# Attention units of two heads in a hybrid attention and MoE step, and one output norm for all tiles

**Trace summary.** How to read it: one execution, slowest core, us unless ns; L and a number is a source line. 1 busy time by engine, 2 the same in 40 slices (tenths; PEclk the granted TensorE clock), 3 DMA queues, 4 the chain that set the end, 5 groups by cost and what they waited for, 6 DMA issues and landing times.

```text
span 1709.4 us, 38137 instructions
## 1 busy us (share of the span) xinstructions
PE 1532.8 (90%) x15840; PEld 727.0 (43%) x15840; DVE 782.5 (46%) x1771; ACT 231.5 (14%) x560; POOL 274.7 (16%) x392
## 2 busy tenths in 40 slices
PE   2998889778998399999999999999999999999944
PEld 2664654455655333433434433333333333333312
DVE  1459998443335633534424335325325335335327
ACT  2141214534322100000000000000000000000101
POOL 1023202200020011121121211211211211211231
PEclk8798999765698599999999999999999999999957
DMA  9235547400074679999999999999999999997983
GB/s 350 89 115 206 197 149 236 92 1 7 1 283 165 272 280 416 420 419 419 420 419 419 420 419 419 419 419 420 419 419 420 418 420 419 419 419 328 366 283 150
DMA packets 88801, 528.70 MB, mean 309 GB/s; under 512 B 20522, under 2 KB 25788, under 8 KB 63404
## 3 DMA queue, kind: packets, MB, share of 16 engines
q1 hardware_dynamic: 55848, 466.51, 66.7%
q0 software_dynamic: 26320, 52.64, 9.4%
q10 hardware_dynamic: 6580, 8.84, 1.6%
HBM read 499.91 MB, written 27.89 MB: 309 GB/s over the span
## 4 chain that ended last, share of the span: by engine, by line
PE 64%; DMA 24%; DVE 5%; ACT 3%; issue 2%; POOL 1%; ACTq 1%; SPq 0%; DVEq 0%; POOLq 0%
PE psum L1687 22%; DMA down_w<-in_w_down 20%; PE psum L1694 19%; PE psum L1517 5%; PE psum L1655 3%; PE psum L1621 2%; PE psum L1525 2%; PE psum L1636 2%; DMA front_ring<-in_w_in 1%; PE psum L1629 1%; PE psum L1496 1%; PE psum L1742 1%; DMA raw_ring<-in_b_mod 1%; PE psum L1470 1%; PE psum L1609 1%
## 5 line engine op out<-in xcount | busy, mean ns | idle before, releaser
L1694 PE MATMUL psum<-down_w,expert_work 128*32 128x256 f32 x6208 | 348.7, 382 | 22.6 <-DMA down_w<-in_w_down 22.0
L1687 PE MATMUL psum<-gu_even,expert_work 128*32 128x512 f32 x3136 | 341.7, 595 | 10.2 <-DVE expert_work L1186 8.9
L1687 PE MATMUL psum<-gu_odd,expert_work 128*32 128x512 f32 x3072 | 332.6, 592 | 0.0
L1191 DVE TENSOR_TENSOR expert_work<-psum,expert_work 128x512 f32<-128x512 f32 x97 | 64.3, 663 | 504.1 <-PE psum L1687 504.1
L1694 PEld LDWEIGHTS psum<-down_w,expert_work 128*32 128x32 f32 x6208 | 200.9, 110 | 184.0 <-issue 32.2
L1687 PEld LDWEIGHTS psum<-gu_even,expert_work 128*32 128x32 f32 x3136 | 103.1, 110 | 238.5 <-issue 233.9
L1433 POOL DMA_DIRECT2D ys_dram<-expert_work x97 | 70.2, 724 | 821.9 <-DVE expert_work L1206 812.6
L1687 PEld LDWEIGHTS psum<-gu_odd,expert_work 128*32 128x32 f32 x3072 | 101.2, 110 | 221.5 <-issue 218.8
L796 ACT ACTIVATE expert_work<-expert_work 128x256 f32<-128x256 f32 x97 | 40.4, 417 | 982.6 <-DVE expert_work L1193 982.6
L1517 PE MATMUL psum<-front_ring,work 128*128 128x512 f32 (+2 forms) x320 | 115.9, 523 | 0.0
L1427 POOL DMA_INDIRECT expert_work<-h_dram,keep x100 | 98.5, 985 | 49.6 <-POOL keep L1423 26.5
(11 more groups left out here) (311 smaller groups left out, 1250.9 us busy)
## 6 DMA issues: line engine op xcount, KB each, us to landing
gu_even<-in_w_gate_up SPq DMA_DIRECT2D x68, 2048.0 KB, 21.8
down_w<-in_w_down SPq DMA_DIRECT2D x66, 2048.0 KB, 18.8
gu_odd<-in_w_gate_up SPq DMA_DIRECT2D x64, 2048.0 KB, 22.7
front_ring<-in_w_mod SPq DMA_DIRECT2D x12, 2048.0 KB
ys_dram<-expert_work POOLq DMA_DIRECT2D x97, 128.0 KB, 14.8
front_ring<-in_w_in SPq DMA_DIRECT2D x4, 2048.0 KB
front_ring<-in_w_mod_final SPq DMA_DIRECT2D x4, 2048.0 KB
front_ring<-in_w_out SPq DMA_DIRECT2D x2, 2048.0 KB
```

The source lines that it names most:

```text
L1191: v.tensor_tensor(gu_s[g_], psum[:, g_, :], bias_b[:, 0:2 * QW], ALU.add).then_inc(gu_added, 1)
L1687: last = mm(psum[GT * u:GT * u + GT, g_, :], lhsT=xT[:, g_, k, :], rhs=w[:, :, u * QW:(u + 1) * QW], start=(k == 0), stop=(k == KD - 1))
L1694: last = mm(down_sum(g_)[GT * u:GT * u + GT, :], lhsT=actT[g_][:, k, :], rhs=dn_slot(c)[:, k % 4, u * QW:(u + 1) * QW], start=(k == 0), st ...
```

**Starting point.**

- Median of 3 runs: 1709.5 us (1708.84 to 1710.19)
- Profiled execution, its own time: 1711.11 us
- Its span in the trace: 1709.4 us
- PE busy: 1532.8 us (90%)
- DVE busy: 782.5 us (46%)
- ACT busy: 231.5 us (14%)
- POOL busy: 274.7 us (16%)
- HBM: 309 GB/s over the span

**Computes.**

```python
qa, ka, va, qi, ki, wi, qg, kg, vg, gg, rg = project_mixer_inputs(h, w_in, ...)
# group A: 8 query heads, 2 key groups, head dim 64; an indexer selects the keys
logits = einsum('bqgrd,bqkgd->bqgrk', qh, k_sel) * hd ** -0.5      # masked by chunk
p = softmax(logits)
oa = einsum('bqgrk,bqkgd->bqgrd', p, v_sel)
# group B: gated linear attention (GLA), 4 heads, dk 64, dv 128, chunks of 64
ob = scores @ vf + (qf * exp(bcum)) @ state                        # state carried on
ob = rms_norm(ob, g_out) * silu(rg)                                # per head
x = x + gt1 * (concat([oa, ob]) @ w_out)
h = modulate(rms_norm(x, g_ffn), sh2, sc2)
x = x + gt2 * moe_ffn(h)                                           # top 4 of 32 experts
y = final_norm(x)
```

**Change tried.** A unit of the prompt's attention is now two heads, head h of key group 0 and head h of key group 1 (h from 0 to 3). Both lie in one transposed block of queries, on partitions 0 to 63 and 64 to 127. Their scores go to the two banks of one group, their maxima and exponentials are made one after the other, and up to eight blocks of probabilities are transposed into one group and copied at once. The values product takes only the 64 columns of each head's own key group, where it took all 128 of both groups, and both heads' results are scaled by one instruction. The second buffer of turned probabilities takes the place of an indexer tile that is done with.

In the linear attention, `go` now leaves its sum in the place of the values (`vg`), and only the squares are summed in that step, in a column block for each tile. Variance, root, inverse root and the scaling are made once for all five tiles, at the values products (2, 1) and (2, 2) of tile 2. Two GLA steps follow each unit throughout.

```diff
-UNITS = [(SAMPLE, 0), (SAMPLE, 1)] + [(t, h) for t in range(4) for h in range(NH)]
+PAIRS = NH // 2
+UNITS = [(SAMPLE, 0), (SAMPLE, 1)] + [(t, h) for t in range(4) for h in range(PAIRS)]
+NORM_VAR, NORM_USE = ("pv", 2, 1), ("pv", 2, 2)
...
-        pace = 2 if u < 4 else 1
-        s += gla[:pace]
-        gla = gla[pace:]
+        s += gla[:2]
+        gla = gla[2:]
...
-        pT = [at.take(512), at.take(512)]
+        pT = [at.take(1024), qi_flat]
...
                 elif kind == "gi":
                     filled(act_e, j)
-                    act_e.wait_ge(o_done, t)
+                    act_e.wait_ge(o_sum, t)
...
                 elif kind == "go":
                     act_e.wait_ge(o_sum, t + 1)
                     for h in range(NBH):
-                        order(sc.activation(gT2[0:R, 0:DV], ot[0:R, h * DV:(h + 1) * DV], ACT.Square,
-                                            accum_out=ss4[0:R, h:h + 1]))
+                        order(sc.activation(gT2[0:R, 0:DV], vg[0:R, t, h * DV:(h + 1) * DV], ACT.Square,
+                                            accum_out=ss4[0:R, NBH * t + h:NBH * t + h + 1]))
                     note(act_e, o_sq)
-                    act_e.wait_ge(o_var, t + 1)
-                    sc.activation(rr4[0:R, :], vv4[0:R, :], ACT.Sqrt).then_inc(o_sqrt, 1)
...
+                if s == NORM_VAR:
+                    act_e.wait_ge(o_var, 1)
+                    sc.activation(rr4, vv4, ACT.Sqrt).then_inc(o_sqrt, 1)
...
+            def gla_norm(s):
+                if s == NORM_VAR:
+                    dve.wait_ge(o_sq, T)
+                    v.tensor_scalar(vv4, ss4, 1.0 / DV, EPS, ALU.mult, ALU.add).then_inc(o_var, 1)
+                if s == NORM_USE:
+                    dve.wait_ge(o_sqrt, 1)
+                    inv_sqrt(r4, rr4, vv4, slice(0, T * NBH), P, r24)
+                    dve.wait_ge(raw_used, 3 * T)
+                    for t in range(T):
+                        R = ROWS[t]
+                        for h in range(NBH):
+                            g = rg[0:R, t, h * DV:(h + 1) * DV]
+                            ins = v.scalar_tensor_tensor(out=g, in0=vg[0:R, t, h * DV:(h + 1) * DV],
+                                                         scalar=r4[0:R, NBH * t + h:NBH * t + h + 1], in1=g,
+                                                         op0=ALU.mult, op1=ALU.mult)
+                        ins.then_inc(o_done, 1)
...
-                    order(v.tensor_tensor(ot[0:R, :], ot[0:R, :], bank(j)[0:R, :], ALU.add))
+                    order(v.tensor_tensor(vg[0:R, t, :], ot[0:R, :], bank(j)[0:R, :], ALU.add))
                     note(dve, done)
                     note(dve, o_sum)
-                    dve.wait_ge(o_sq, t + 1)
-                    v.tensor_scalar(vv4[0:R, :], ss4[0:R, :], 1.0 / DV, EPS, ALU.mult, ALU.add).then_inc(o_var, 1)
-                    dve.wait_ge(o_sqrt, t + 1)
-                    inv_sqrt(r3, rr4, vv4, slice(0, 4), R)
-                    dve.wait_ge(raw_used, 3 * T)
-                    for h in range(NBH):
-                        g = rg[0:R, t, h * DV:(h + 1) * DV]
-                        ins = v.scalar_tensor_tensor(out=g, in0=ot[0:R, h * DV:(h + 1) * DV],
-                                                     scalar=r3[0:R, h:h + 1], in1=g, op0=ALU.mult, op1=ALU.mult)
-                    ins.then_inc(o_done, 1)
...
+                    if t != SAMPLE:
+                        r2_ = rinv[:, 2 * (u % 4):2 * (u % 4) + 2]
+                        order(v.reciprocal(r2_, ars[:, 2 * (u % 4):2 * (u % 4) + 2]))
+                        v.tensor_tensor(catA[0:R, t, :].rearrange("p (g r d) -> p g r d", g=2, r=PAIRS)[:, :, h, :],
+                                        bank(j)[0:R, 0:2 * HD].rearrange("p (g d) -> p g d", g=2),
+                                        r2_[0:R].unsqueeze(2).to_broadcast([R, 2, HD]), ALU.mult).then_inc(done, 1)
+                        gla_norm(s)
+                        continue
...
-                    turned_p, val = (pTs[s[2]][0], Vs) if t == SAMPLE else (pT[u % 2], va)
-                    for x in range(nb):
-                        last = mm(bank(j)[:, 0:P], lhsT=turned_p[:, x * P:(x + 1) * P], rhs=val[:, x, :],
-                                  start=(x == 0), stop=(x == nb - 1 and t != SAMPLE))
+                    if t != SAMPLE:
+                        for g_ in range(2):
+                            for x in range(nb):
+                                last = mm(bank(j)[:, HD * g_:HD * g_ + HD],
+                                          lhsT=pT[u % 2][:, (g_ * nb + x) * P:(g_ * nb + x + 1) * P],
+                                          rhs=va[:, x, HD * g_:HD * g_ + HD], start=(x == 0), stop=(x == nb - 1))
```

More of the change, by code:

```diff
@@ L58 @@
 ORDER = [SAMPLE, 0, 1, 2, 3]
-UNITS = [(SAMPLE, 0), (SAMPLE, 1)] + [(t, h) for t in range(4) for h in range(NH)]
-LAST = [NH - 1] * 4 + [1]
+PAIRS = NH // 2
+UNITS = [(SAMPLE, 0), (SAMPLE, 1)] + [(t, h) for t in range(4) for h in range(PAIRS)]
+LAST = [PAIRS - 1] * 4 + [1]
+NORM_VAR, NORM_USE = ("pv", 2, 1), ("pv", 2, 2)
 UNIT = {x: u for u, x in enumerate(UNITS)}
@@ L284, in build @@
         graw = [kiTs[:, 0:512], kiTs[:, 512:1024]]
-        pTs = [(qiT.rearrange("p k n -> p (k n)")[:, 0:1024], kiT[:, 0:P]), (kiTs[:, 0:1024], kiT[:, P:2 * P])]
+        qi_flat = qiT.rearrange("p k n -> p (k n)")[:, 0:1024]
+        pTs = [(qi_flat, kiT[:, 0:P]), (kiTs[:, 0:1024], kiT[:, P:2 * P])]
         qaTs = csg
         osum = [cc[:, 0:64], cc[:, 64:128]]
-        pT = [at.take(512), at.take(512)]
+        pT = [at.take(1024), qi_flat]
         amx = at.take(16)
@@ L337, in build @@
         ss, vv, rr, r2, r3 = (sm.take(8) for _ in range(5))
-        ss4, vv4, rr4 = (sm.take(4) for _ in range(3))
         cgt, thr8, ngate = sm.take(1), sm.take(8), sm.take(1)
@@ L345, in build @@
         f1, f2, f3, f4, f5, f6, f7 = (sm.take(nR) for _ in range(7))
+        ss4, vv4, rr4, r4, r24 = f1, f2, f3, f4, f5
         negm = sm.take(16)
@@ L760, in _ @@
                     u = UNIT[s[1:]]
-                    n = -(-NKEYS[t] // P)
+                    n = 2 * (-(-NKEYS[t] // P))
                     filled(act_e, j)
-                    if u >= 4:
-                        filled(act_e, JOB[("pv", *UNITS[u - 2])])
-                    sc.activation(pT[u % 2][:, 0:n * R], bank(j)[:, 0:n * R], ACT.Copy).then_inc(done, 1)
+                    filled(act_e, JOB[("pv", *UNITS[u - 2])])
+                    sc.activation(pT[u % 2][:, 0:n * R], group(j)[:, 0:n * R], ACT.Copy).then_inc(done, 1)
                 elif kind == "catT":
@@ L790, in _ @@
                         in_sbuf(act_e, ("pv", *UNITS[u - 4]))
-                    sc.activation(prob[u % 3][:, 0:n], prob[u % 3][:, 0:n], ACT.Exp, bias=negm[:, u % 3:u % 3 + 1],
-                                  accum_out=ars[:, u % 4:u % 4 + 1]).then_inc(probs_made, 1)
+                    if t == SAMPLE:
+                        spans = [(0, n)]
+                    else:
+                        spans = [(CW * x, CW * x + n) for x in range(2)]
+                    for x, (lo_, hi_) in enumerate(spans):
+                        ins = sc.activation(prob[u % 3][:, lo_:hi_], prob[u % 3][:, lo_:hi_], ACT.Exp,
+                                            bias=negm[:, 2 * (u % 3) + x:2 * (u % 3) + x + 1],
+                                            accum_out=ars[:, 2 * (u % 4) + x:2 * (u % 4) + x + 1])
+                    ins.then_inc(probs_made, 1)
+                if s == NORM_VAR:
+                    act_e.wait_ge(o_var, 1)
+                    sc.activation(rr4, vv4, ACT.Sqrt).then_inc(o_sqrt, 1)
             def gate_sigmoid(n, g_):
@@ L839, in _, with inv_sqrt @@
             v = nc.vector
-            def inv_sqrt(out, root, var, n, rows):
+            def inv_sqrt(out, root, var, n, rows, spare=r2):
                 o, r, x = out[0:rows, n], root[0:rows, n], var[0:rows, n]
                 order(v.reciprocal(o, r))
-                tmp = r2[0:rows, 0:o.shape[1]]
+                tmp = spare[0:rows, 0:o.shape[1]]
                 order(v.tensor_tensor(tmp, o, o, ALU.mult))
@@ L849, in inv_sqrt @@
                 order(v.tensor_tensor(o, o, tmp, ALU.mult))
+            order(v.memset(ss4, 1.0))
             v.memset(ss, 1.0).then_inc(ss_clear, 1)
@@ L1048, in _ @@
                         dve.wait_ge(mask_spread, 1)
+                    m0 = amx[:, 2 * (u % 3):2 * (u % 3) + 1]
+                    if t != SAMPLE:
+                        for x in range(2):
+                            order(v.tensor_tensor_reduce(out=prob[u % 3][:, CW * x:CW * x + n], in0=bank(j, x)[:, 0:n],
+                                                         in1=score[t][:, 0:n], scale=HD ** -0.5, scalar=NEG,
+                                                         op0=ALU.add, op1=ALU.max,
+                                                         accum_out=amx[:, 2 * (u % 3) + x:2 * (u % 3) + x + 1]))
+                        note(dve, done)
```

(43 more changed lines are left out.)

**Outcome.** The kernel now needs 3.5% less time.

The changed kernel takes 1650.5 us (median of 4 runs, 1645.0 to 1652.2), the kernel before 1709.2 us: the ratio is 0.965, interval 0.963 to 0.968. Outside the attention nothing moved: from the first transposes for the output product to the end of the span it was 1234.5 us before (474.87 to 1709.4) and 1235.6 us after (412.78 to 1648.4). So all of the gain lies between about 318 us and those transposes: 156.8 us before (318.06 to 474.87), 94.6 us after (318.18 to 412.78).

What follows compares the result with a forecast made beforehand. The prediction took TensorE to set the pace of the attention stage, waiting 18.8 us for VectorE. From 1709.5 us it took 17 us of waits and 7 us of clock: about 1686 us, range 1662 to 1699.

Steps and rivals of the forecast that it cites:

- That TensorE sets the pace of the attention, and all gain there reaches the end: Attention stage: TensorE is busy for most of it, its waits lie on the chain, and the experts' loads await its end.
- 17 of 18.8 us of waiting for VectorE gained: Output norm of the linear attention in each tile: TensorE waits 18.8 us for VectorE, about 17 us of it gained.
- Nearly nothing for the narrow values product: Values products: weights' turn seems to bound them, 214 ns a record at 128 columns, 225 ns for router records of 32.
- No term for the scores: Score products in the attention: the sum 1709.5 - 17 - 7 counts only waits and clock, nothing for them.
- 7 us for the clock, because it would rise without the standstills: Attention: without five standstills the clock may rise earlier; 14 us of TensorE work at the upper level gives 7 us.
- A clock that stays up from the start: Attention: if the clock stays up from the sample's units on, some 50 us come off, giving 1660 us.
- The one late norm, with 20 scalings in a block, hides behind the work of a pair: Tile 2: one late round trip hides behind a pair of heads' TensorE work, about 7 us at the lower clock.
- the block gives back part of the gain: Slow case: norms of all tiles, 20 scalings in one block, give back part of what the waits gained; 1717 us.
- The strongest way to the slow side: Products of 64 columns keep the clock at 1.2 GHz through the attention, doubling its last 19 us; with the block, 1717 us.

**Why the prediction was right in direction and wrong in size.**

The forecast was 1686 us, 1662 to 1699; the kernel takes 1650.5 us, where it took 1709.2 us before.

**The main cause.** Two things of the change act, and the granted clock multiplies both. First, a unit now holds one head of each key group, on different halves of TensorE's rows, and their score products (queries times keys) run at the same time: at full clock two heads with 512 keys take 1.08 us, where one took 1.05 us. With the two heads of a unit taken from the same key group, and all else as changed, the kernel took 1678.5 us: this is the largest part, 28 of the 59 us (27 by the ratios to the kernel before). Second, the norm of the linear attention no longer stops VectorE, and TensorE behind it, in each tile. With the norm moved alone the kernel took 1687.9 us, 1.2% or 20 us less than before. With the norm put back into each tile and the pairs kept, it took 1673.3 us, 23 us more than the changed kernel (25 by the ratios). Taken one after the other, by the ratios 0.988, 0.981 and 0.965 to the kernel before, the norm alone gives 20 us, pairs without the overlap (two heads of one key group, with all else that the pairs bring) 13 us more, and the overlap 27 us more. What within the pairs is worth the 13 us was not isolated. Under all of it lies the clock: its mean in the attention went from 0.60 to 0.81, which by length times clock makes, as an estimate, 33 to 41 of the stage's 62 us. That the clock is a cause and not only a companion is shown by the kernel before with 24.7 us of useless matmuls put into its waits: it took 1685.2 us, with a clock of 0.84 in the stage.

**That TensorE sets the pace of the attention, and all gain there reaches the end: right.** The stage lost 62 us, and the span 61 us.

**17 of 18.8 us of waiting for VectorE gained: right for VectorE, but not all of it was kept.** Those waits fell from 18.8 to 1.7 us. But waits for copies on ScalarE grew from 1.9 to 8.8 us, so that all waiting fell by 10 us only. What taking the norm out is worth in time is 20 to 25 us, since the clock comes with it.

**Nearly nothing for the narrow values product: right.** With all 128 columns in the pairs the kernel took 1645.2 us, which can't be told from 1650.5, and the stage took 94.7 us against 94.6. At full clock a record took 110 ns with 64 columns and 112 ns with 128. The Trainium skill, in "TensorE: Matmul & The Clock Gate", section "LDWEIGHTS (loading the stationary operand)", says that the time of a weight load goes by the columns of the weights; both forms here load 128, and the trace agrees in that both take the same time.

**No term for the scores: the step that failed.** The prediction's sum held the waits and the clock, and nothing for the values product. It had no term for the score products, whose count and sizes were unchanged. The diff shows the two heads on partitions 0 to 63 and 64 to 127, and the profile before had the price: one head 2.00 us at half clock with 512 keys. At half clock and with 384 keys, a pair took 1.65 us in the run with the norm in each tile, one head 1.58 us before. By the rows of before, all prompt scores were 8 x (0.72 + 1.15 + 1.58 + 2.00) = 44 us at half clock, and half of that, 22 us at half clock or 11 at full, was to be had (an estimate). With the clock that came with it, the overlap was worth 27 to 28 us. The Trainium skill, in "TensorE: Matmul & The Clock Gate", section "Part 3: Packing small matmuls — row/col tiling", says that matmuls on different row groups of the array run concurrently; the trace agrees, 1.08 us for four records against 1.05 us for two.

**7 us for the clock, because it would rise without the standstills: far too small, and only half of its reason holds.** The effect is 33 to 41 us by the estimate above; in the sum this is the term that was missed by most, and part of it came with the overlap of the scores. A clock that stays up from the start was named, at 1660 us, and left outside the range; the kernel came in below that with a mean clock of only 0.81, since the overlap of the scores was in neither figure. Filled in its waits with matmuls on the whole array, the old kernel had 0.84. But with the norm moved alone, and with pairs within one key group, TensorE was busy for 10.00 of 10 us and the clock stayed at 0.50, from 350 to 420 and from 350 to 430 us. In both, the clock was 1.00 from 344 to 348 us and fell between 348 and 350 us, behind a short stop: TensorE had been busy for 1.3 and 1.4 of the 2 us before. The Trainium skill, in "TensorE: Matmul & The Clock Gate", section "Part 1: The HAM clock gate (the "warmup" mystery)", says that the gate goes by how busy TensorE has recently been; busy by the profile's records was not enough here, and the measurement decides. The kind of product does not decide it alone either: single heads on one half of the rows, one after the other, ran at a clock of 1.00 for 30 us (410 to 440 us) behind the last block of the added matmuls, and in the kernel before the clock rose at about 461 us amid the same work. So either level can last for tens of microseconds of the same kind of work. What lifts the clock at one moment and not at another was not isolated.

**The one late norm, with 20 scalings in a block, hides behind the work of a pair: wrong.** The block holds VectorE for 5.3 us from 388.78 us on. At full clock a pair of tile 2 goes by in 3.2 us (the values products of two neighbouring pairs began at 378.87 and 382.09 us), and behind the block's start the clock was 0.63 from 390 to 400 us and 0.52 from 400 to 410 us. With the scalings spread over five values products the kernel took 1639.8 us, about 11 us less (7 us less than the kernel with the block and products of 128 columns, by the ratios). The hiding place was measured at half clock, where two heads took 7.4 us (3.69 us each); with the clock up and the scores overlapped, they took less than half of it. That the block gives back part of the gain stood in the prediction too, but only on its slow side.

**The strongest way to the slow side, narrow products that hold the clock down: it did not happen.** The clock was 1.00 for 380 to 390 us among products of 64 columns.

**What to carry to other kernels.**

Where products contract over 64 partitions, look at which partitions neighbours in the program use: put two of them on different halves next to each other. The second was nearly free here. Price a change of TensorE's stage twice, once in work and once in the granted clock, and read how long something can hide at the clock that the kernel will have, not at the one that it had. A narrower product with weights as wide was no saving here; and work that waits on another engine is best moved in small pieces, since one block of 5 us cost some 7 to 11 us here.

**What the runs showed of the hardware that was not expected.**

- TensorE busy without a gap from 350 to 430 us at a granted clock of 0.50 (pairs within one key group).
- The same kind of work, single heads on one half of the rows, at a granted clock of 1.00 from 410 to 440 us (the kernel before with matmuls added in its waits).
- A kernel that got 22 us faster by 24.7 us of added useless work.
- Two score products of 64 partitions each overlap almost completely: 1.08 us for two heads, 1.05 us for one, at full clock; 3.71 us for two heads on the same partitions at half clock.
